# Gated units: score products alternated over row groups, levels gathered by predicated copies

### What does this kernel compute?

```python
def _gated_linear_chunked(q, k, v, log_f):
    gc = jnp.cumsum(log_f, axis=3)
    causal = jnp.tril(jnp.ones((c, c), dtype=bool))[:, :, None]
    ...
        diff = g_n[:, :, :, None, :] - g_n[:, :, None, :, :]
        decay = jnp.exp(jnp.where(causal, diff, -jnp.inf))
        scores = jnp.einsum('bhcd,bhsd,bhcsd->bhcs', q_n, k_n, decay)
        o = jnp.einsum('bhcs,bhsv->bhcv', scores, v_n) + ...
```

### Which lines change?

The score products of a unit are issued level by level, alternating between its heads: two heads on two groups of 64 rows and two banks, or four heads on four groups of 32 rows and four banks. A unit of four heads signals both its pairs at once, when its last product is done, and waits until both pairs of banks are free. Banks are now free when the pair in them has been gathered (`dve_pT`), no longer when it has been masked (`dve_mask`, which is dropped). The mask multiplication and the six additions give way to seven predicated copies, each fenced from the one before, that take the chosen elements of each level, and the diagonal, from PSUM into a 128-column buffer; the buffers are zeroed once. The masks are the old ones, read as unsigned integers.

```diff
@@
-        pM = (area(7808, 2, 512), area(8832, 2, 512))
+        pM = (area(7808, 2, P), area(8064, 2, P))
@@ -561,9 +562,11 @@
         UNITS = [(t, g) for t in range(TT) for g in range(3)]
         UNIT_PAIRS = [(u, h) for u, (t, g) in enumerate(UNITS) for h in ((0, 2) if g == 0 else (0,))]
 
-        def pairs_before(u):
-
-            return sum(n < u for n, _ in UNIT_PAIRS)
+        PAIRS_TO = [sum(of <= u for of, _ in UNIT_PAIRS) for u in range(len(UNITS))]
+
+        def score_banks(n):
+
+            return 2 + 2 * (n % 2), 3 + 2 * (n % 2)
 
         def turned(u):
 
@@ -1002,18 +1005,24 @@
             def unit_scores(n):
 
                 u, h0 = UNIT_PAIRS[n]
-                dim = 32 if UNITS[u][1] == 0 else 64
+                if h0:
+                    return
+                quad = UNITS[u][1] == 0
+                dim = 32 if quad else 64
                 q, k = turned(u)
-                if n >= 2:
-                    pe.wait_ge(m["dve_mask"], n - 1)
-                for h in range(2):
-                    r = slice(dim * (h0 + h), dim * (h0 + h) + dim)
-                    bank = 2 + 2 * (n % 2) + h
-                    for lev in range(6):
+                last = n + quad
+                if last >= 2:
+                    pe.wait_ge(m["dve_pT"], last - 1)
+                sides = [(slice(dim * h, dim * h + dim), bank) for h, bank in enumerate(score_banks(n))]
+                if quad:
+                    sides += [(slice(dim * h, dim * h + dim), bank) for h, bank in zip((2, 3), score_banks(n + 1))]
+                for lev in range(6):
+                    for r, bank in sides:
                         out = ps[:, bank, lev * CH:(lev + 1) * CH].rearrange("p (b m) -> p b m", m=32 >> lev)
                         pe.matmul(out, kX[u % 2][r, lev], half_of(qX[u % 2][r, lev], lev, "p"), start=True, stop=True)
+                for r, bank in sides:
                     ins = pe.matmul(ps[:, bank, 384:512], k[r], q[r], start=True, stop=True)
-                ins.then_inc(m["pe_sc"], 1)
+                ins.then_inc(m["pe_sc"], 2 if quad else 1)
 
             def unit_values(n):
 
@@ -1025,7 +1034,7 @@
                 for h in range(2):
                     o = (2 * g + 2 if g else 0) + h0 + h
                     v = ZV + 256 + 64 * o
-                    ins = pe.matmul(ps[:, 7, 64 * o:64 * o + 64], pM[n % 2][:, h, 384:512], z[:, t, v:v + 64], start=True, stop=True)
+                    ins = pe.matmul(ps[:, 7, 64 * o:64 * o + 64], pM[n % 2][:, h], z[:, t, v:v + 64], start=True, stop=True)
                 ins.then_inc(m["pe_o"], 1)
 
 
@@ -1865,7 +1874,7 @@
                 q_, k_ = turned(u)
                 pool.wait_ge(m["act_fade"], u + 1)
                 if u >= 2:
-                    pool.wait_ge(m["pe_sc"], pairs_before(u - 1))
+                    pool.wait_ge(m["pe_sc"], PAIRS_TO[u - 2])
                 s(pool.tensor_tensor(qX[u % 2], fades[u % 2][:, 0:6], bc(q_.unsqueeze(1), 6, P), ALU.mult), m["pool_qx"])
                 s(pool.tensor_tensor(qgT[:, 2 + g, tok], q_, fades[u % 2][:, 6], ALU.mult))
                 s(pool.tensor_copy(cdecay[:, 2 + g, 2 * t:2 * t + 2], fades[u % 2][:, 6, CH - 1:P:CH]), m["pool_qk"])
@@ -2281,29 +2290,31 @@
 
                 dve.wait_ge(m["act_fade"], u + 1)
                 if u >= 2:
-                    dve.wait_ge(m["pe_sc"], pairs_before(u - 1))
+                    dve.wait_ge(m["pe_sc"], PAIRS_TO[u - 2])
                 s(dve.tensor_tensor(kX[u % 2], fades[u % 2][:, 0:6], bc(turned(u)[1].unsqueeze(1), 6, P), ALU.mult), m["dve_qk"])
 
-            def masked(n):
+            def picked(n):
 
                 dve.wait_ge(m["pe_sc"], n + 1)
                 if n >= 2:
                     dve.wait_ge(m["pe_o"], n)
-                b = 2 + 2 * (n % 2)
-                s(dve.tensor_tensor(pM[n % 2], ps[:, b:b + 2, :], bc(K["halves"].unsqueeze(1), 2, 512), ALU.mult), m["dve_mask"])
-
-            def summed(n):
-
-                total = pM[n % 2][:, :, 384:512]
+                first, second = score_banks(n)
+                scores = ps[:, first:second + 1]
                 for lev in range(6):
-                    dst = half_of(total, lev, "p h")
-                    s.fence()
-                    s(dve.tensor_tensor(dst, dst, pM[n % 2][:, :, lev * CH:(lev + 1) * CH].rearrange("p h (b m) -> p h b m", m=32 >> lev), ALU.add),
-                      m["dve_pT"] if lev == 5 else None)
+                    if lev:
+                        s.fence()
+                    cols, form = slice(lev * CH, (lev + 1) * CH), dict(m=32 >> lev)
+                    s(dve.copy_predicated(half_of(pM[n % 2], lev, "p h"),
+                                          bc(chosen[:, cols].rearrange("p (b m) -> p b m", **form).unsqueeze(1), 2, CH // form["m"], form["m"]),
+                                          scores[:, :, cols].rearrange("p h (b m) -> p h b m", **form)))
+                s.fence()
+                s(dve.copy_predicated(pM[n % 2], bc(chosen[:, 384:512].unsqueeze(1), 2, P), scores[:, :, 384:512]), m["dve_pT"])
 
             def four(ap):
                 return ap.rearrange("p (a b) c -> p a b c", b=2)
 
+            chosen = K["halves"].bitcast(U32)
+            s(dve.memset(area(7808, 4, P), 0.0))
             dve.wait_ge(m["act_lfr"], 1)
             for t in range(TT):
                 ins = dve.tensor_tensor(lf_lo[t][:].rearrange("p a b -> p (a b)")[:, 0:384], lf[:, t], lf_hi[:, t].bitcast(F32), ALU.subtract)
@@ -2317,8 +2328,7 @@
                 faded(t)
             s.fence()
             for n, (u, h0) in enumerate(UNIT_PAIRS):
-                masked(n)
-                summed(n)
+                picked(n)
                 if u + 2 < len(UNITS) and (n + 1 == len(UNIT_PAIRS) or UNIT_PAIRS[n + 1][0] > u):
                     faded(u + 2)
                 if n == 4:
```

More of the change, by code:

```diff
@@ L11 @@
 I32 = mybir.dt.int32
+U32 = mybir.dt.uint32
 AX_X = mybir.AxisListType.X
@@ L343, in hybrid_two_block_kernel @@
             "pool_natB", "pe_tB", "dve_tB", "pool_kt", "dve_qgA", "pe_scA", "dve_pA", "pe_kkB", "dve_nB",
-            "pe_fade", "act_fade", "dve_qk", "pool_qx", "pool_qk", "dve_kv", "pe_tail", "act_tail", "pool_tail", "act_lfr", "dve_lfr", "pe_sc", "dve_mask", "dve_pT", "pe_o", "act_o",
+            "pe_fade", "act_fade", "dve_qk", "pool_qx", "pool_qk", "dve_kv", "pe_tail", "act_tail", "pool_tail", "act_lfr", "dve_lfr", "pe_sc", "dve_pT", "pe_o", "act_o",
             "pe_kv", "dve_state", "pe_inter", "dve_inter",
```

### Where does the old version spend its time?

The page is one execution under the profiler, slowest core; times in us unless marked ns, Lnnn a source line. Parts: engine busy times, 40 slices in busy tenths (PEclk is TensorE's granted clock), DMA queues, the critical chain, the costliest instruction groups (busy, mean ns, idle before and its releaser), DMA issues.

```text
span 1307.9 us, 22970 instructions
## 1 busy us (share of the span) xinstructions
PE 1215.8 (93%) x8942; PEld 1154.5 (88%) x8942; DVE 900.5 (69%) x1522; ACT 655.2 (50%) x994; POOL 86.4 (7%) x79
## 2 busy tenths in 40 slices
PE   6999989999998999997998989999899898999995
PEld 6998889888988999997996789999899778999995
DVE  5764565355747788777586678877676766787775
ACT  5763103234445566555564455655465545565552
POOL 0064213010000000000000000000000000000000
PEclk9989559899999999998997999999999889999997
DMA  9531001044424555535421345555453213455541
GB/s 353 172 109 65 1 33 49 1 145 169 165 70 150 195 208 217 195 108 205 152 97 49 108 151 182 206 194 192 142 190 118 92 33 130 148 209 197 178 152 47
DMA packets 37680, 182.40 MB, mean 139 GB/s; under 512 B 4320, under 2 KB 4592, under 8 KB 29296
## 3 DMA queue, kind: packets, MB, share of 16 engines
q1 hardware_dynamic: 36896, 178.63, 38.8%
q0 software_dynamic: 720, 2.88, 0.7%
HBM read 180.45 MB, written 1.05 MB: 139 GB/s over the span
## 4 chain that ended last, share of the span: by engine, by line
PE 63%; issue 17%; DVE 12%; ACT 5%; DMA 3%; POOL 1%; SPq 0%; POOLq 0%; DVEq 0%; ACTq 0%
PE ps L619 16%; PE ps L620 15%; PE ps L621 15%; DVE w_lo L1924 4%; PE ps L1014 3%; ACT w_hi L1419 2%; DMA raw<-in_win 2%; DVE xn L1942 2%; PE ps L1274 1%; PE ps L1114 1%; DVE hT_lo L1934 1%; DVE arena L2527 1%; PE ps L1125 1%; PE ps L1124 1%; DVE res L1999 1%
## 5 line engine op out<-in xcount | busy, mean ns | idle before, releaser
L1924 DVE TENSOR_TENSOR w_lo<-raw,w_hi 128x1024 fp32r<-128x1024 f32 (+4 forms) x246 | 390.2, 1595 | 119.1 <-ACT w_hi L1419 118.4
L619 PE MATMUL ps<-hT_hi,w_hi 128*128 128x256 f32 x1440 | 410.0, 285 | 13.8 <-DVE w_lo L1924 6.7
L1419 ACT ACTIVATE w_hi<-raw 128x1024 fp32r<-128x1024 f32 (+4 forms) x246 | 330.8, 1352 | 150.8 <-PE ps L621 127.5
L620 PE MATMUL ps<-hT_lo,w_hi 128*128 128x256 f32 x1440 | 405.1, 281 | 0.0
L621 PE MATMUL ps<-hT_hi,w_lo 128*128 128x256 f32 x1440 | 404.6, 281 | 0.0
L619 PEld LDWEIGHTS ps<-hT_hi,w_hi 128*128 128x128 f32 x1440 | 277.4, 193 | 20.2 <-issue 12.2
L620 PEld LDWEIGHTS ps<-hT_lo,w_hi 128*128 128x128 f32 x1440 | 275.7, 191 | 0.0
L621 PEld LDWEIGHTS ps<-hT_hi,w_lo 128*128 128x128 f32 x1440 | 275.4, 191 | 0.0
L619 PE MATMUL ps<-w_hi,hT_hi 128*128 128x378 f32 (+2 forms) x448 | 160.6, 358 | 22.9 <-DVE w_lo L1924 12.2
L619 PE MATMUL ps<-a_hi,w_hi 128*128 128x256 f32 x528 | 148.6, 281 | 10.0 <-DVE a_lo L2054 10.0
L620 PE MATMUL ps<-w_lo,hT_hi 128*128 128x378 f32 (+2 forms) x448 | 156.2, 349 | 0.0
(11 more groups left out here) (331 smaller groups left out, 1418.1 us busy)
## 6 DMA issues: line engine op xcount, KB each, us to landing
raw<-in_ffn_b SPq DMA_DIRECT2D x63, 1024.0 KB, 5.6
raw<-in_ffn_b SPq DMA_DIRECT2D x63, 512.0 KB, 3.7
raw<-in_win SPq DMA_DIRECT2D x32, 756.0 KB, 4.6
raw<-in_win SPq DMA_DIRECT2D x20, 776.0 KB, 5.8
raw<-in_wo SPq DMA_DIRECT2D x24, 512.0 KB, 4.2
raw<-in_wk SPq DMA_DIRECT2D x8, 512.0 KB, 3.7
raw<-in_wv SPq DMA_DIRECT2D x8, 512.0 KB, 4.4
raw<-in_wout SPq DMA_DIRECT2D x8, 512.0 KB, 4.7
```

The lines of the kernel that those rows point to most:

```text
L619: pe.matmul(out, a_hi_, b_hi, start=start, stop=False)
L620: pe.matmul(out, a_hi_, b_lo, start=False, stop=False)
L1419: act.activation(w_hi[:, slot, lo:hi], raw[:, slot, lo:hi], ACT.Copy).then_inc(hi_done[part], 1)
L1924: dve.tensor_tensor(w_lo[:, slot, lo:hi], raw[:, slot, lo:hi], w_hi[:, slot, lo:hi].bitcast(F32), ALU.subtract).then_inc(lo_done[part], 1)
```

### What were the times without the change?

| | us |
|---|---|
| time, median of 3 runs | 1302.86 (1300.37 to 1306.9) |
| profiled execution, its own time | 1309.69 |
| its span in the profile | 1307.9 |
| TensorE busy | 1215.8 (93%) |
| VectorE busy | 900.5 (69%) |
| ScalarE busy | 655.2 (50%) |

### Did it help?

The edit saved 1.5% of the run time.

The changed kernel takes 1281.84 us, the median of 4 runs (1275.68 to 1286.5), against 1301.61 us for the kernel before in the same comparison. The ratio is 0.985, with a 95% interval from 0.980 to 0.990: faster by 1.5%, some 20 us. The forecast was 1286 us, from 1276 to 1297 us.

A forecast was written before the change was run, and what follows sets the result against it. The prediction took TensorE to bound the gated units, at half clock. Its walk through eight pairs gave 42 us for the 58.9 us stage, 17 us less, all reaching the end: 1286 us, range 1276 to 1297 us.

The forecast's parts named there:

- What bound the units: Gated units: TensorE bounds them, busy 56.67 of 58.9 us at a granted clock of 0.50; VectorE busy 32.23 us.
- a product that already alternated: Before the units, 128 columns over two 64-row groups: 0.07 us a record, 0.14 us at half clock, against 0.37 us.
- 51.2 us of scores: Gated units: 224 records of score products take 39.5 + 11.7 us; in alternating order some 25 us expected.
- its walk through the units: Gated units, eight pairs with products, fades (2 us) and values (1 us): 42 us for the stage, 17 us less.
- the term for two heads: Score products of a pair of heads in the gated units: 3 us after the change.
- the term for four heads: Score products of a unit of four heads in the gated units: 5 us after the change.
- 2.7 us a pair: Gathering on VectorE: seven predicated copies take 2.7 us, against 3.3 us for mask and sums.
- the forecast's 0.35 us for a sum: VectorE, each of a pair's six sums before the change: 0.35 us, beside 1.22 us for the mask.
- The step that did not come true: Second unit of four heads: waits until the pair before it is gathered, and VectorE idles while it runs.
- What the units gain: Units to kernel end: nothing outside changes and what follows starts earlier, so the 17 us should reach the end.
- The strongest case for a slower kernel: Beyond the units: TensorE's gaps keep half clock, predicated copies are slow, 1312 us; chance of slower 0.04.

### Why was the prediction right?

**What bound the units.** The forecast was that TensorE's score products bound them, at half clock. It holds: with the new order alone the kernel took 1285.53 us against 1302.35 us (ratio 0.990, 0.985 to 0.994) and the units 44.0 us against 58.9 us, and with the predicated copies alone the time did not change measurably (ratio 1.001, 0.997 to 1.005).

**The main cause.** In these units products that use different rows of the array overlap, and products on the same rows follow one another. All score products together took 43.3 us before and 18.7 us after, and the units are 19.7 us shorter. Here are, at the same half clock, the products of 64 columns of the units of two heads of 64 rows:

| order of the products | rows | banks | 96 records of 64 columns, us | per record, us |
|---|---|---|---|---|
| head by head | same | same | 20.1 | 0.21 |
| alternating | same | alternate | 21.5 | 0.22 |
| alternating | alternate | alternate | 11.3 | 0.12 |

The middle line is a run in which every head's product was taken from the first head's rows; its gated units took 69.2 us, against 39.2 us in the changed kernel and 58.9 us before. So it is the rows, not the PSUM banks, that bring the gain. Whether rows alone would do, with one bank, was not tried. The Trainium skill says in "TensorE: Matmul & The Clock Gate", Part 3, under "The mechanism", that a weight load overlaps products in flight only when the row groups differ. The three lines agree with that. For four groups of 32 rows with 512 columns the Trainium skill gives in the same part, under "Measured speedup vs the span model", a speed-up of 3.07. Here the 56 records of four heads of 32 rows took 3.4 us at half clock, against 9.95 us (first unit) and two times 5.56 us (second) before, which is a factor of 3.0 and 3.3.

**The sizes.** The forecast took from a product that already alternated that two row groups overlap by a factor of two or more. For the products of two heads it was 1.65 (5.56 us to 3.37 us for 28 records), less than that; for four heads it was 3.0 to 3.3. The forecast also read 51.2 us of scores before, which is the sum of two groups that overlap in part (43.3 us by the timeline), and put them at some 25 us after, while its walk through the units has 22 us: 3 us for each of the four units of two heads and 5 us for each of the two units of four. Measured were 3.4 us for each unit of two heads and, for four heads, 1.8 us in the first unit (at full clock) and 3.4 us in the second (at half clock). So the term for two heads was 0.4 us too small, four times, and the term for four heads was mis-sized the other way: it allowed them little more overlap than two, while four groups do twice as many records in the same time. The products took 18.7 us in all, 3.3 us less than in the walk, and the units 39.2 us against the forecast 42 us, 2.8 us less. 1.5 of the 3.3 us are luck, the full clock of the first unit; without it the units would have taken about 40.7 us.

**VectorE's part.** The copies were put at 2.7 us a pair against 3.3 us for mask and sums. They took 2.7 us. Mask and sums took 3.2 us in four pairs and 3.85 us in the other four, those beside which GpSimd works; the forecast's 0.35 us for a sum is the mean of the two kinds (292 and 404 ns), and that a copy, at 0.345 us, came out at that mean is luck. Alone the copies bring next to nothing: in the run that has only them the units took 57.6 us against 58.9 us, of which 0.9 us is a clock that fell later and 0.5 us the shorter gathering of the last pair. On top of the new order the units are 4.8 us shorter with the copies (39.2 against 44.0). 1.5 us of that are again the first unit of four heads, which happened to run before the clock fell in the changed kernel (1.8 us) and after it in the kernel with the order alone (3.4 us). The remaining 3.3 us go with the copies (and with the later release of the banks that comes with them), because the gathering is then on the chain of waits (5% of it before the change, 23% after): TensorE waits 6.9 us for the gathered scores, against 10.1 us for masked and summed ones.

**The step that did not come true.** The second unit of four heads was expected to wait until the pair before it was gathered. TensorE was still busy with its fade product, which ended at 143.44 us; the last copy ended at 143.36 us. Only VectorE idled, 2.6 us, as it did behind the two units of two heads ahead of it (2.7 and 2.6 us). In a run with the four heads done as two pairs the units took 38.7 us, but the clock rose for 3.5 us in it, so the worth of the group of four for the whole kernel stays open.

**From the units to the end.** What the units gain was expected to reach the end. The medians differ by 19.8 us, and the ratio's interval is worth some 13 to 26 us: the 19.7 us of the units fit into it, and that the two figures agree to 0.1 us is chance. The strongest case for a slower kernel, half clock beyond the units through TensorE's gaps, did not come: the clock stayed at 0.50 for 10.2 us behind the units, against some 11 us before, and then went to 1.00. The 25.8 us between the two profiled spans are not all the change's: about 5 us lie ahead of the units, where the profiled execution of before had a dip of the clock to 0.77 between 80 and 95 us and that of after had not.

### What carries over to other kernels?

Where products use only part of the array's rows, order them so that neighbours lie on different row groups (and, as here, in banks of their own), level by level and not head by head; look for a group whose mean duration stays and whose busy time divided by its count falls. Then read the chain of waits again, since the engine that takes the results may bind next: here the copies alone were worth 0.5 us, and about 3.3 us behind the faster products. And compare the length of the stage, not the span of two executions, when the granted clock differs somewhere else, and look at the clock inside the stage too: here it gave one run 1.5 us and another 0.9 us that no edit had earned.

### What did the runs show of the hardware?

- A predicated copy from PSUM of 128 elements a partition takes 345 ns, and one of 256 takes 0.44 us, whether GpSimd works beside it (346 to 348 ns) or not (342 to 345 ns).
- An addition of 128 elements from SBUF to SBUF takes 292 ns where GpSimd is idle, and 404 ns in the mean of the six of a pair beside which GpSimd works on operands in SBUF; the longest took 824 ns.
- Alternating over banks on the same rows was a little slower than going head by head: 0.22 us a record of 64 columns against 0.21 us, and 6.35 us against 5.56 us for all 28 records of two heads. Why was not tried.
- The clock was granted at its lower level, 1.2 GHz, over nearly all of the gated units in all six traces, from at most 2.1 us before their first product or within 5.5 us behind it; in one trace it rose for 3.5 us inside them. From 120 to 128.6 us TensorE was busy for 6.65 us before the change, and the clock fell at about 127 us; in the changed kernel it was busy for 3.75 us, and the clock fell at about 128.7 us. In the units TensorE was then busy for 56.67 of 58.9 us (before) and about 32 of 39 us (after), and the clock stayed low.
- The same 56 records of four heads of 32 rows took 1.8 us at full clock and 3.4 us at half clock.
